# Last state-space reads issued by GpSimd, last two output weight chunks moved behind the last write

## The edit

GpSimd issues the reads of pairs 12 to 15, behind its last `diag` tile. SyncE's stream becomes write 12, chunk 6, write 13, chunk 7, write 14, write 15, chunk 8, chunk 9, then the first up-projection weights. GpSimd casts and scales chunks 8 and 9 behind its reads, and ScalarE no longer does. Each of the last three writes has a semaphore of its own.

```diff
@@ act
                 if q >= 12:
-                    for i in ((3, 4), (5,), (6,), (7, 8))[q - 12]:
+                    for i in ((3, 4), (5,), (6,), (7,))[q - 12]:
                         gate_weights(i)
 
         e.activation(gs[0][:, 0:2], scalars, AF.Sigmoid).then_inc(*up("sig", "table"))
-        gate_weights(9)
         half_by_tokens()
@@ pool
+        gs_v = gs_d.rearrange("(t c) g n -> c g t n", t=8)
+
+        def pair_in(q):
+            e.wait_ge(*at(f"g_pair{q - 12}" if q > 12 else "g_out", q))
+            for g in (2 * q, 2 * q + 1):
+                e.dma_start(out=z3[16 * (g - 24):16 * (g - 24) + 16].rearrange("p (t n) -> p t n", t=8), in_=gs_v[:, g]).then_inc(*up(f"y_in{q - 12}", q, 16))
+        e.wait_ge(*at("rot", (11, 1)))
+        for q in range(12, 16):
+            pair_in(q)
+        for i in (8, 9):
+            e.wait_ge(*at(f"w_in{i % 3}", ("gate", i)))
+            e.tensor_scalar(woutb[:, i - 2, :], wstD[i % 3], gmix[:, i - 2:i - 1], None, ALU.mult).then_inc(*up("w_late", i))
         for s in PH_C:
             e.wait_ge(*end(s))
@@ sp
         def pair_out(q):
             e.wait_ge(*at("gelu", q))
-            e.dma_start(out=gs_d[:, 2 * q:2 * q + 2, :], in_=yq(2 * q, 2)).then_inc(*up("g_outb" if q % 2 else "g_out", q, 16))
-
-        def pair_in(q):
-            e.wait_ge(*at("g_outb" if q % 2 else "g_out", q))
-            for g in (2 * q, 2 * q + 1):
-                e.dma_start(out=z3[16 * (g - 24):16 * (g - 24) + 16].rearrange("p (t n) -> p t n", t=8), in_=gs_v[:, g]).then_inc(*up(f"y_in{q - 12}", q, 16))
+            e.dma_start(out=gs_d[:, 2 * q:2 * q + 2, :], in_=yq(2 * q, 2)).then_inc(*up(f"g_pair{q - 12}" if q > 12 else "g_out", q, 16))
+
         pair_out(12)
         gate_weights(6)
+        pair_out(13)
         gate_weights(7)
-        pair_out(13)
-        pair_in(12)
         pair_out(14)
+        pair_out(15)
         gate_weights(8)
-        pair_in(13)
-        pair_out(15)
         gate_weights(9)
-        pair_in(14)
-        pair_in(15)
         e.dma_start(out=wus0.rearrange("p c n -> p (c n)"), in_=wup_d[0]).then_inc(*up("w_in3", ("up", 0), 16))
-        e.wait_ge(*at("w_out", 8))
+        e.wait_ge(*at("w_late", 8))
         e.dma_start(out=g2, in_=g2_d).then_inc(*up("g2_in", "all", 16))
```

More of the change, by code:

```diff
@@ L59 @@
 cl_in cl_b cl_a cl ly2 kt kt_out t_zero t_put
-arg magic ang sin absv cos decay coef bu_pre pre swap state st_copy bu rot_v rot_sum scan rot y_acc dsk_lo diag gelu g_out g_outb y_in y_in0 y_in1 y_in2 y_in3 y_bf y_bf1
-g2_in w_glu w_out glu gate gated gsq gss gstd grs mix_s xc_in0 xc_in1 xc_in2 xc_in3 xc_in4 xc_in5 xc_in6 xc_in7 bias_q proj res res_sq
+arg magic ang sin absv cos decay coef bu_pre pre swap state st_copy bu rot_v rot_sum scan rot y_acc dsk_lo diag gelu g_out g_pair1 g_pair2 g_pair3 y_in y_in0 y_in1 y_in2 y_in3 y_bf y_bf1
+g2_in w_glu w_out w_late glu gate gated gsq gss gstd grs mix_s xc_in0 xc_in1 xc_in2 xc_in3 xc_in4 xc_in5 xc_in6 xc_in7 bias_q proj res res_sq
 res_std res_rstd res_hn res_tp hn2T hs_out0 hs_out1 hs_out2 hs_out3
@@ L68 @@
 PH_P = "cl_b cl_a cl ly2 kt kt_out t_zero t_put".split()
-PH_C = "y_acc gelu w_out warm y_bf y_bf1 g_out g_outb".split()
+PH_C = "y_acc gelu w_out w_late warm y_bf y_bf1 g_out g_pair1 g_pair2 g_pair3".split()
 PH_D = ("glu gate gated gsq gss gstd grs mix_s proj res res_sq res_std "
```

## What the kernel has to compute

```python
_, states = lax.associative_scan(combine, (a, bu), axis=1)
y = jnp.einsum('gcp,blgp->blgc', c_c, states).real + d_skip * uf
...
y = jax.nn.gelu(s5_ssm(u, ...))
ssm = y * jax.nn.sigmoid(y @ w_glu[i] + b_glu[i])
mix = jnp.concatenate([rms_norm(attn, g_attn[i]), rms_norm(ssm, g_ssm[i])], axis=-1)
h = h + mix @ w_out[i]
h = h + conv_ffn(rms_norm(h, ln2_g[i]), w_up[i], conv_w[i], conv_b[i], w_down[i])
```

## The kernel as it stood

| what | value |
|---|---|
| time, median of 3 runs | 1100.86 us (1099.46 to 1101.01) |
| time of the profiled execution | 1099.85 us |
| span of its slowest core | 1098.3 us |
| TensorE, VectorE, ScalarE, GpSimd busy | 79%, 69%, 57%, 38% |
| TensorE idle ahead of the first gate product | 14.92 us, until 512.17 us |
| DMA engines, 498 to 504 us | share 1.04, 274 GB/s |
| DMA engines, 504 to 512 us | share 0.90, 245 GB/s |
| GpSimd cast, 128x2048 f32 to bf16 | 1892 ns |

### Profiler output for the unedited kernel

How to read it: one execution, slowest core, us unless ns; L and a number is a source line. 1 busy time by engine, 2 the same in 40 slices (tenths; PEclk the granted TensorE clock), 3 DMA queues, 4 the chain that set the end, 5 groups by cost and what they waited for, 6 DMA issues and landing times.

```text
span 1098.3 us, 18840 instructions; the slowest of 8 cores (1087.8 to 1098.3 us)
## 1 busy us (share of the span) xinstructions
PE 868.1 (79%) x5383; PEld 462.4 (42%) x5383; DVE 757.7 (69%) x1273; ACT 627.3 (57%) x1258; POOL 414.9 (38%) x364
## 2 busy tenths in 40 slices
PE   2689986877784243443788799999999999999997
PEld 1355442444443122221333355555555555444443
DVE  3457667778778899982688878888888888433232
ACT  3686653889876576735644566666666666311111
POOL 0503425998206255441400045555555555100000
PEclk9999997899997577656899999999999999999999
DMA  8933571979910442277056433333333332233332
GB/s 219 297 120 118 162 166 38 207 184 204 203 47 2 60 78 58 52 199 230 1 175 208 174 115 116 115 116 116 115 116 116 115 117 77 96 115 115 116 114 77
DMA packets 52020, 139.33 MB, mean 127 GB/s; under 512 B 14840, under 2 KB 19576, under 8 KB 48704
## 3 DMA queue, kind: packets, MB, share of 16 engines
q1 hardware_dynamic: 45424, 125.29, 35.7%
q0 software_dynamic: 6496, 12.85, 7.2%
HBM read 125.97 MB, written 20.99 MB: 134 GB/s over the span
## 4 chain that ended last, share of the span: by engine, by line
PE 65%; DVE 11%; issue 7%; DMA 7%; ACT 5%; SPq 4%; DVEq 0%; POOL 0%; ACTq 0%; POOLq 0%
PE psum L831 28%; PE psum L857 14%; PE psum L575 7%; PE psum L792 3%; PE psum L607 3%; DMA xt<-xw 3%; PE psum L802 3%; DMA gs<-Zp 2%; DVE ptb L1325 2%; PE psum L583 1%; DVE xr L1481 1%; SPq L1676 1%; SPq L1657 1%; ACT hnb L875 1%; PE psum L764 1%
## 5 line engine op out<-in xcount | busy, mean ns | idle before, releaser
L831 PE MATMUL psum<-hn2T,wub 128*128 128x412 bf16 (+1 forms) x1760 | 308.3, 338 | 1.3 <-ACT hn2T L1083 1.3
L831 PEld LDWEIGHTS psum<-hn2T,wub 128*128 128x128 bf16 x1760 | 172.1, 98 | 136.8 <-issue 3.3
L1510 DVE SCALAR_TENSOR_TENSOR accv<-psum,cw_s,accv 128x410 f32<-128x410 f32 (+1 forms) x220 | 140.9, 640 | 52.8 <-ACT accv L1101 52.8
L1627 POOL TENSOR_TENSOR actT<-accg,accv 128x410 bf16<-128x410 f32 (+1 forms) x110 | 116.3, 1058 | 122.9 <-ACT accg L1106 122.9
L857 PE MATMUL psum<-wdb,actT 128*128 128x512 bf16 x704 | 152.1, 379 | 0.0
L575 PE MATMUL psum<-winu,hnT 128*128 128x512 bf16 x512 | 131.0, 403 | 16.6 <-ACT hnT L893 14.8
L1510 DVE SCALAR_TENSOR_TENSOR accg<-psum,cw_s,accg 128x410 f32<-128x410 f32 (+1 forms) x220 | 139.9, 636 | 4.2 <-ACT accg L1101 4.1
L1101 ACT ACTIVATE accv<-psum,cb_s,cw_s 128x410 f32<-128x410 f32 (+1 forms) x110 | 76.5, 696 | 75.2 <-PE psum L831 74.2
L857 PEld LDWEIGHTS psum<-wdb,actT 128*128 128x128 bf16 x704 | 68.9, 98 | 83.0
L1101 ACT ACTIVATE accg<-psum,cb_s,cw_s 128x410 f32<-128x410 f32 (+1 forms) x110 | 76.5, 696 | 30.2 <-PE psum L831 28.3
L1119 ACT ACTIVATE osq<-ob 128x1024 bf16<-128x1024 f32 x16 | 16.9, 1058 | 125.7 <-DVE ob L1527 125.7
(11 more groups left out here) (242 smaller groups left out, 1496.2 us busy)
## 6 DMA issues: line engine op xcount, KB each, us to landing
xt<-xw SPq DMA_DIRECT2D x64, 512.0 KB, 5.1
wus<-wup SPq DMA_DIRECT2D x22, 1024.0 KB, 6.2
wds<-wdown SPq DMA_DIRECT2D x22, 512.0 KB, 4.0
hnT<-xc POOLq DMA_DIRECT2D x40, 256.0 KB, 7.1
xr<-xo SPq DMA_DIRECT2D x16, 512.0 KB, 4.0
hs<-xr SPq DMA_DIRECT2D x16, 512.0 KB, 2.7
hr<-hs SPq DMA_DIRECT2D x16, 512.0 KB, 4.1
out<-ob SPq DMA_DIRECT2D x16, 512.0 KB, 2.9
```

Source lines behind the costliest of these rows:

```text
L831: ins = e.matmul(ps[(2 * k + gv) % 8][:, 0:n + 2], wgt[:, dc, gv * 128:(gv + 1) * 128], hn2T[:, dc, t0:t0 + n + 2], start=(dc == 0), stop= ...
L1510: e.scalar_tensor_tensor(a, ps[(2 * k + gv) % 8][:, 1 - i:n + 1 - i], cw3[:, ch, 1 - i:2 - i], a, ALU.mult, ALU.add).then_inc(*up("tap", ( ...
L1627: e.tensor_tensor(actT[:, fc, t0:t0 + n], accg[k % 3][:, 0:n], accv[k % 3][:, 0:n], ALU.mult).then_inc(*up("act_out", k))
```

## Timing with the edit

New time over old: 1.0036, so close to no change.

The changed kernel takes 1106.49 us in the median of 20 runs, against 1101.97 us for the kernel before in 20 runs beside them. The ratio is 1.0036, 95% interval 1.0021 to 1.0052: slower by 0.36%, about 4 us. The medians contain disturbed runs, which the ratio leaves out. The profiled execution took 1106.46 us, with cores from 1092.9 to 1104.9 us.

A forecast was written before the change was run, and what follows sets the result against it. Bound by one transfer chain, last write then last read, with DMA engines full: 501.7 (write landed) + 1.1 (issue) + 5.7 (read) gives 508.5 against 509.3, 0.8 us earlier; forecast 1099.9 us, range 1097.3 to 1102.0.

The forecast's parts named there:

- The step that failed: Last read on the chain, issue to landing: 5.7 us beside two weight chunks and 1 MB of weights, against 5.36 before.
- The write landing earlier: Write of pair 15: leaves 0.5 us earlier, saves 1.3 us with a weight chunk behind it, lands near 501.7, not 503.5.
- GpSimd's issuing: Between last write and last read: GpSimd issues the two reads in 0.55 us each, 1.1 us in the sum.
- The fear that GpSimd's transfers land late by themselves: Last read from GpSimd: its transfers landed after 4.3 us at best, 7.1 in the median, against 5.36 on the chain.
- the case against itself: Last read takes 7.1 us or more, lands at 510.5; with late chunk 9 cast, 1102.5 us; slower by over 0.2%: 0.16.
- The casts: Last two casts, moved to GpSimd: under 4 us together behind the last issue at 502.8, ending near 508, just hidden.

## Looking back

### Why the prediction was wrong

**The direction.** Forecast was 1099.9 us, with a range up to 1102.0, from a sum that made the kernel 0.8 us faster; measured were 1106.49 us against 1101.97 us, a ratio of 1.0036 (1.0021 to 1.0052), about 4 us slower. (From the 1100.86 us measured before, the sum's 0.8 us would give 1100.1 us.)

**The main cause.** In the kernel before, SyncE could issue the first 1 MB of up-projection weights only after it had waited for the last write and issued the last read. When the reads went to GpSimd, that wait left SyncE's stream, and the 1 MB went out at 499.3 us, some 4 us ahead of the last read at 503.4 to 503.9 us. Both then shared full DMA engines. The last read, on which ScalarE, VectorE and TensorE all wait, took 10.1 us from issue to landing in the median of the cores, where it had taken 5.3 us. The changed kernel with only the 1 MB (and `g2` behind it) held until the last read had landed took 1098.72 us, ratio 0.9994 (0.9978 to 1.0009), and its read landed in 5.1 us. And with all reads issued by SyncE and `g2` behind them, putting the 1 MB ahead of the last two pairs' reads instead of behind them turned a ratio of 1.0014 into 1.0040 and lengthened the stretch from the last GELU to the first gate product from 16.2 to 18.5 us. It is the order of the transfers that costs; that GpSimd issues the reads costs nothing that shows once the loads are held.

**The step that failed.** The prediction did see that two weight chunks and the 1 MB would lie on SyncE's queue from about 499 us and share the engines with the last read. It gave that read 5.7 us, that is 0.3 us more than before for the company of 2 MB; on the slowest core it took 10.60 us. That term alone is 4.9 us too small. The two weight chunks by themselves were not what cost: they stood ahead of the read also in the run with the 1 MB and `g2` held, and it landed in 5.1 us. The same rate used for the write would have come closer for the 1 MB: at the 274 GB/s of the profile before it is, as an estimate, 3.8 us of full engines, and it now stood ahead of the critical transfer instead of behind it. That leaves 1.1 us of the term without a cause that a run shows. The landing of the last read was forecast at 508.5 us and came at 514.47: 4.9 us of the 6.0 are this term, and 1.1 us are the write's landing.

**The write landing earlier.** The prediction let the last write leave 0.5 us earlier and took 1.3 us off its duration, because a weight chunk no longer stood ahead of it. The write did leave right behind its GELU, on the slowest core 0.67 us after the GELU's start instead of 1.13. It then took 4.88 us against 5.02 before: 0.1 us saved, not 1.3. The reason given, that the write was slow because the engines were full, does not carry it on this core: from 498 to 504 us they now moved 1.21 MB (202 GB/s, share 0.80) and before 1.64 MB (274 GB/s, share 1.04). The queues of the changed kernel in that time:

```profile
q1 hardware_dynamic: 372, 0.93, 56.3%
q0 software_dynamic: 104, 0.28, 23.2%
```

What set the write's 4.88 us stays open; on the other cores the share while their write was under way was 0.91 to 1.04. In the median of the cores the last write that the reads wait for had landed 5.0 us after the last GELU's start, before 6.2, so some 1.2 us were won there, and the read's longer landing took them back several times over.

**GpSimd's issuing.** 1.1 us for two reads was forecast, 1.05 us measured. The fear that GpSimd's transfers land late by themselves was unfounded: with the 1 MB and `g2` held, they landed in 5.1 us, against 5.3 us for SyncE's before. The prediction also named the case against itself, a last read of 7.1 us or more under 2 MB of competing weights. Competing loads were the right mechanism, but this too was sized too small: 10.6 us, not 7.1, and 1102.5 us for the kernel, not 1106.49.

**The casts.** Both together were given under 4 us on GpSimd, behind a last issue at 502.8 us, which makes 506.8 us at most; the prediction wrote near 508. They took 5.66 us. They were hidden all the same: on the slowest core they ended at 510.73 us, the read landed at 514.47 us. With the casts left on GpSimd and the 1 MB and `g2` held there was no loss (ratio 0.9994), and with the casts back on ScalarE and only the reads moved the kernel was no faster (1.0051), so they are no part of the loss.

**Two queues side by side.** In 506 to 508 us GpSimd's queue moved 37 packets and SyncE's 45, on the slowest core; in 504 to 506 us the counts were 9 and 188. The Trainium skill says, in "DMA: Bandwidth & Descriptors", section "Queues, rings and completion order", that each DMA engine round-robins between the queue rows that have work, packet by packet. The trace of 506 to 508 us agrees with it; the counts of 504 to 506 us are far from even, and whether GpSimd's packets were ready for the engines then, the profile does not show. If turns by the packet were what held the read up, smaller packets beside it should free it; with the 1 MB in rows of 1 KB it landed in 9.5 us instead of 10.1, so this case does not bear that out.

**What stays open.** How much of the 4 us is `g2`'s: held alone it left the stretch at 19.2 us, but the time came to a ratio of 1.0015 (1.0001 to 1.0030). What the write's duration depends on. And why the loss with GpSimd's queue (19.4 us) is 0.9 us more than with SyncE's alone (18.5 us).

### What to carry to other kernels

A wait in a queue's stream holds back not only the transfer that needs it but everything behind it. Before such a wait is moved to another engine, look for what was standing behind it and will now start early, and ask whether it then competes with a transfer on the critical chain; if it is not needed soon (here GpSimd first used it at 546 us), give it a wait of its own. Where the DMA engines are full, price each megabyte that comes to stand ahead of a critical transfer at the measured rate, whichever queue it is in. Here that estimate is 3.8 us; in one queue the 1 MB made the read 2.7 us longer.

### What was not expected of the hardware

Once SyncE's queue held several large loads, reads issued by GpSimd got next to nothing for 2 us (0.04 of 0.83 MB in 504 to 506 us) and then moved beside them. The same shows elsewhere: with the 1 MB in rows of 1 KB, GpSimd's queue moved nothing from 501 to 503 us, though its reads issued from 499.8 us on were still under way, and SyncE's moved 0.81 MB. So in this kernel a second queue is no fast lane past a backlog. Moving the 1 MB from behind the reads to ahead of them made the read slower by 2.7 us in one queue (6.8 to 9.5 us). In two queues, holding it and `g2` back altogether made the read 5.0 us faster (10.1 to 5.1 us).

GpSimd's cast with a scale per partition is dear: 2.84 us for 128x1024 from float32 to bfloat16, where its plain cast of twice the size took 1.89 us and ScalarE's scaled cast of the same chunk 1.15 us.
